# A final semaphore wait carried by its instruction, and both directions of an S5 scan on VectorE

### Which function is being tuned?

```python
for d in range(2):
    ab_re, ab_im, cf_re, cf_im = s5_discretise(a_re[d], a_im[d], log_dt[d])
    ub_re = cf_re * bu_re - cf_im * bu_im
    ub_im = cf_re * bu_im + cf_im * bu_re
    if d == 1:
        ub_re, ub_im = jnp.flip(ub_re, axis=1), jnp.flip(ub_im, axis=1)
    # x[t] = ab * x[t-1] + ub[t], complex
    x_re, x_im = complex_linear_scan(ab_re, ab_im, ub_re, ub_im, x0_re, x0_im)
    finals.append(jnp.stack([x_re[:, -1], x_im[:, -1]], axis=1))
    ...
```

### What was edited?

The helper that emits the waits can hold the last one back; an operation then carries that wait itself, instead of a wait instruction ahead of it. This holds for every operation of PE, ACT, DVE and POOL; DMA issues keep separate waits. In the S5 scan both directions become one set of four DVE operations per step on 128 x 64 elements, and the two products are added to each other before they are added to the state.

```diff
--- before.py
+++ after.py
@@ -73,9 +73,10 @@
                 add((s, v))
         return toks
 
-    def _emit_waits(self, e, toks, skip_own=False):
+    def _emit_waits(self, e, toks, skip_own=False, attach=False):
         eng = self.eng[e]
         seen = self.seen[e]
+        need = []
         for s, v in toks.items():
             if skip_own and s == e:
                 continue
@@ -83,8 +84,14 @@
                 v = max(v, self.cnt[s])
             if seen.get(s, 0) >= v:
                 continue
+            need.append((s, v))
+            seen[s] = v
+        last = None
+        if attach and need:
+            last = need.pop()
+        for s, v in need:
             eng.wait_ge(self.sems[s], v)
-            seen[s] = v
+        return last
 
     def _record(self, tok, reads, writes):
         s, v = tok
@@ -98,8 +105,10 @@
 
     def op(self, e, fn, reads=(), writes=(), inc=True):
         toks = self._collect(reads, writes)
-        self._emit_waits(e, toks, skip_own=(e == 'pe'))
+        last = self._emit_waits(e, toks, skip_own=(e == 'pe'), attach=True)
         ins = fn(self.eng[e])
+        if last is not None:
+            ins._wait_ge(self.sems[last[0]], last[1])
         tok = (e, self.cnt[e] + 1)
         if inc:
             self.cnt[e] += 1
@@ -1127,22 +1136,22 @@
             tap("s5_V%d" % l, VX, 'VX')
             if stop in ('S2', 'S2c'):
                 return
-            ts_ = [A.alloc("ts%d" % i, [16, 2]) for i in range(4)]
+            ts_ = [A.alloc("ts%d" % i, [16, 2, 2]) for i in range(4)]
             for i in range(128):
                 bnd = (i % 32 == 0 and i > 0)
-                for d in range(2):
-                    eng = 'dve' if d == 0 else 'pool'
-                    c1 = (C1r if bnd else C1)[:, :, d, :]
-                    c2 = (C2r if bnd else C2)[:, :, d, :]
-                    xp = VX[:, :, d, :, i]
-                    xsw = VX[:, :, d, ::-1, i]
-                    cur = VX[:, :, d, :, i + 1]
-                    t1, t2 = ts_[2 * d], ts_[2 * d + 1]
-                    k1, k2, kv = 'ts%d' % (2 * d), 'ts%d' % (2 * d + 1), 'VXd%d' % d
-                    cx.op(eng, lambda e: tt_(e, t1, xp, c1, ALU.mult), ['VX', kv, 'C1', 'C1r'], [k1])
-                    cx.op(eng, lambda e: tt_(e, t2, xsw, c2, ALU.mult), ['VX', kv, 'C2', 'C2r'], [k2])
-                    cx.op(eng, lambda e: tt_(e, cur, cur, t1, ALU.add), ['VX', kv, k1], [kv])
-                    cx.op(eng, lambda e: tt_(e, cur, cur, t2, ALU.add), ['VX', kv, k2], [kv])
+                c1 = (C1r if bnd else C1)
+                c2 = (C2r if bnd else C2)
+                xp = VX[:, :, :, :, i]
+                xsw = VX[:, :, :, ::-1, i]
+                cur = VX[:, :, :, :, i + 1]
+                t1, t2 = ts_[0], ts_[1]
+                for kv in ('VXd0', 'VXd1'):
+                    pass
+                cx.op('dve', lambda e: tt_(e, t1, xp, c1, ALU.mult), ['VX', 'VXd0', 'C1', 'C1r'], ['ts0'])
+                cx.op('dve', lambda e: tt_(e, t2, xsw, c2, ALU.mult), ['VX', 'VXd0', 'C2', 'C2r'], ['ts1'])
+                cx.op('dve', lambda e: tt_(e, t1, t1, t2, ALU.add), ['ts0', 'ts1'], ['ts0'])
+                cx.op('dve', lambda e: tt_(e, cur, cur, t1, ALU.add), ['VX', 'VXd0', 'ts0'], ['VXd0'])
+            cx.lastw['VXd1'] = cx.lastw['VXd0']
             tap("s5_X%d" % l, VX, 'VXd0')
             tap("s5_Xb%d" % l, VX, 'VXd1')
             fst = A.alloc("fst", [4, 128])
```

### What does the profiler show before the change?

The page is one execution under the profiler, slowest core; times in us unless marked ns, Lnnn a source line. Parts: engine busy times, 40 slices in busy tenths (PEclk is TensorE's granted clock), DMA queues, the critical chain, the costliest instruction groups (busy, mean ns, idle before and its releaser), DMA issues.

```text
span 3746.8 us, 28222 instructions; the slowest of 8 cores (3712.3 to 3746.8 us)
## 1 busy us (share of the span) xinstructions
PE 1494.2 (40%) x6844; PEld 697.4 (19%) x6844; DVE 1414.1 (38%) x3297; ACT 643.9 (17%) x1316; POOL 396.9 (11%) x1304
## 2 busy tenths in 40 slices
PE   1433323266235510347934331422661445103388
PEld 0211111111023310113411110211110333002133
DVE  0344532211166557132432445122111665671334
ACT  0322222222100000031122121222220001001211
POOL 0000001100000047300000000011000000472000
PEclk8655566555555555568967555655555555555799
DMA  7200030000000000114332000300000000001232
GB/s 144 35 5 5 6 57 0 12 0 0 9 0 1 1 1 1 24 26 64 57 68 36 6 5 4 56 0 12 0 0 9 1 0 1 1 1 24 43 59 68
DMA packets 102945, 78.78 MB, mean 21 GB/s; under 512 B 37872, under 2 KB 96944, under 8 KB 102528
## 3 DMA queue, kind: packets, MB, share of 16 engines
q0 software_dynamic: 56192, 54.84, 9.7%
q1 hardware_dynamic: 46592, 22.16, 2.4%
HBM read 122.89 MB, written 8.91 MB: 35 GB/s over the span
## 4 chain that ended last, share of the span: by engine, by line
PE 31%; DVE 22%; DMA 13%; issue 12%; ACT 10%; POOL 10%; SPq 1%; DVEq 1%; POOLq 0%; ACTq 0%
PE psb L283 25%; DVE sb_s5arena_f L849 8%; POOL sb_s5arena_f L849 7%; PE psb L281 6%; DMA sb_wring<-w_in 4%; ACT sb_PT L757 3%; DVE sb_S L493 2%; DVE sb_sdv L537 1%; DMA sb_wring<-w_ada 1%; DMA sb_s5arena_f<-s_d 1%; SPq L118 1%; DVEq L86 1%; DMA o_s<-sb_s5arena_f 1%; DVE sb_oT L508 1%; DMA sb_rcol<-rcol 1%
## 5 line engine op out<-in xcount | busy, mean ns | idle before, releaser
L849 DVE TENSOR_TENSOR sb_s5arena_f<-sb_s5arena_f 128x32 f32<-128x32 f32 (+4 forms) x1746 | 517.9, 319 | 132.7 <-DVE sb_s5arena_f L849 4.6
L849 POOL TENSOR_TENSOR sb_s5arena_f<-sb_s5arena_f 128x32 f32<-128x32 f32 x1024 | 271.5, 275 | 1330.7 <-DVE sb_s5arena_f L849 1219.1
L283 PE MATMUL psb<-sb_hT,sb_wring 128*128 128x512 bf16 x1280 | 309.5, 392 | 107.0 <-DMA sb_wring<-w_in 98.6
L283 PE MATMUL psb<-sb_ident_f,sb_s5arena_f 128*128 128x128 f32 (+3 forms) x332 | 93.0, 441 | 590.7 <-DVE sb_s5arena_f L849 511.6
L763 DVE RECIPROCAL sb_rden<-psb 128x512 f32<-128x512 f32 x16 | 53.7, 3357 | 391.6 <-PE psb L283 391.6
L281 PE MATMUL psb<-sb_s5arena_f 64*64 64x128 f32 (+1 forms) x768 | 152.5, 444 | 115.7 <-DVE sb_s5arena_f L849 82.3
L283 PEld LDWEIGHTS psb<-sb_ident_f,sb_s5arena_f 128*128 128x128 f32 (+3 forms) x332 | 70.6, 285 | 618.1 <-issue 614.5
L283 PE MATMUL psb<-sb_PT,sb_Vt 128*128 128x512 bf16 x192 | 112.7, 587 | 174.5 <-ACT sb_PT L757 174.5
L283 PEld LDWEIGHTS psb<-sb_hT,sb_wring 128*128 128x128 bf16 x1280 | 125.9, 100 | 273.9 <-issue 137.6
L283 PE MATMUL psb<-sb_wring,sb_hT 128*128 128x512 bf16 (+2 forms) x512 | 106.4, 373 | 173.4 <-DMA sb_wring<-w_in 172.1
L757 ACT ACTIVATE sb_PT<-psb 128x512 bf16<-128x512 f32 x192 | 114.6, 597 | 330.2 <-PE psb L283 330.2
(11 more groups left out here) (241 smaller groups left out, 2158.3 us busy)
## 6 DMA issues: line engine op xcount, KB each, us to landing
sb_wring<-w_in POOLq DMA_DIRECT2D x24, 1024.0 KB, 14.6
sb_wring<-w_ada POOLq DMA_DIRECT2D x12, 1024.0 KB, 15.8
sb_x_sb<-x SPq DMA_DIRECT2D x1, 4096.0 KB, 20.7
sb_wring<-w_out POOLq DMA_DIRECT2D x4, 1024.0 KB, 10.7
y<-sb_x_sb SPq DMA_DIRECT2D x1, 4096.0 KB, 11.7
sb_bada<-b_ada SPq DMA_DIRECT2D x2, 1536.0 KB, 8.4
o_gla<-sb_stg SPq DMA_DIRECT2D x32, 64.0 KB, 1.5
o_ckv<-sb_stgkv SPq DMA_DIRECT2D x16, 128.0 KB, 1.7
```

What stands on the lines that cost most here:

```text
L283: return cx.op('pe', lambda e: e.matmul(out, lhsT, rhs, start=start, stop=stop), reads, writes, inc=inc)
L849: return e.tensor_tensor(out=o, in0=a, in1=b, op=op)
```

### How fast was the old version?

| | |
|---|---|
| time, median of 3 (lowest to highest) | 3755.73 us (3744.86 to 3758.52) |
| profiled execution: time, span of its slowest core | 3747.81 us, 3746.8 us |
| busy in the span: PE, DVE, ACT, POOL | 1494.2, 1414.1, 643.9, 396.9 us |
| chain that ended last: PE, DVE, DMA, issue, ACT, POOL | 31%, 22%, 13%, 12%, 10%, 10% |
| POOL's scan operations: first start in layer 0, last start in layer 1 | 1348.8 us, 3404.0 us |
| granted TensorE clock, mean | 0.595 |

### Did it help?

Change in run time: -8.7%.

| | before | after |
|---|---|---|
| time, median | 3751.61 us (10 runs) | 3427.94 us (9 runs) |
| ratio | | 0.9135 (0.9122 to 0.9148) |
| profiled execution: span of the slowest core | 3746.8 us | 3426.9 us |
| mean granted TensorE clock | 0.595 | 0.602 |

The change saves 324 us, 8.65%. The forecast was 3565 us, 3460 to 3690: the sign was right, and the gain was 1.7 times the 193 us that the sum gave. In some executions the cores of one die show a lower granted clock and the time is longer (one of the nine after the change: 3489.86 us at 0.584); the ratios, and the medians of the experiments, leave out the executions recorded as slow.

What follows compares the result with a forecast made beforehand. The prediction took POOL's direction to set the scan's end, and waits between dependent operations to cost time everywhere. Savings of 62 (merged scan), 31 (scan waits) and 100 us (waits elsewhere) sum to 193, giving 3565 us, range 3460 to 3690.

Steps and rivals of the forecast that it cites:

- the sign: For the whole kernel, the prediction claimed a faster time, with chances of 0.91 faster, 0.05 no change, 0.04 slower.
- the price of a hop: At dependent operations, an attached wait takes off 0.04 us: 31 us over 768 scan steps, 100 us over 2,500 waits elsewhere.
- The merged scan: In each layer's S5 scan, DVE doing both directions takes 160 us: 31 us saved per layer, 62 in all.
- DVE no longer sharing with POOL: In each merged scan, DVE without POOL beside it takes an estimated 15 us less, from about 175 to 160 us.
- an undisturbed operation: On DVE, an uncontended 128x32 operation takes 0.18 us, against 251 ns on average.
- 32 more elements: In DVE's scan operations, doubling the tile from 32 to 64 elements adds 24 ns, at 0.76 ns per element.
- What set the end of the scan: In each layer's scan, POOL's direction ends last: 512 operations in 191.5 us, the copy behind having waited 29.13 us.
- The forecast's way to a slower kernel: In the scan, strided 64-element operations cost nearly twice, attached waits save nothing: scan 215 us, kernel 3800 us; slower had chance 0.04.

### Why the prediction had the sign right and the size wrong

The main cause of the gain is the attached wait. Of the 324 us that the change saved, it saved 240 alone, with the scan left on two engines; the merged scan alone saved 75. What it removes is a separate wait instruction between the update of a semaphore and the start of the operation that needs it, on a chain that is made of thousands of such hops.

**The step that failed is the price of a hop.** The forecast took 0.04 us off each dependent hop, by an estimate out of a gap of 0.10 us, for 768 steps in the scan and some 2,500 elsewhere: 131 us. Measured, a dependent DVE operation starts 0.21 us after its predecessor instead of 0.28, and in the merged scan the attached wait took off 28.4 us per layer for 384 steps, 74 ns each. 3,268 hops at 74 ns would have given 242 us instead of 131, and a total near 3450 us. The number of hops wasn't far off: outside the scans the chain of the slowest core has some 2,170 fewer separate waits after the change, and issue together with the sequencers' pieces fell there from 436 to 202 us (counted in the two traces). That sum is read off the chain and is not itself the time saved: with 5109 wait instructions put back that never wait it rose to 390 us, and the kernel took only 51 us more.

**The price stood in the trace before.** The chain in order of time cuts the 0.10 us between two dependent operations into 0.03 of issue, 0.02 of the wait instruction (DVEq) and 0.04 to 0.05 of issue behind it. The last two belong to the separate instruction, and both went. Other hops gained more than DVE's own: on the chain, a matmul that waits for ACT started 136 ns after the semaphore's update before and 46 ns with the change (medians of some 290 hops), and one that waits for POOL 242 and 135 ns (32 hops). The waits of a whole exchange show it without the chain. MLA's, before and then after (who <- whom: us in total, times, longest):

```profile
ACT sb_PT L757 <- PE psb L283: 330.2, 190, 2.0
...
PE psb L283 <- ACT sb_PT L757: 174.5, 192, 2.2
```

```profile
ACT sb_PT L766 <- PE psb L292: 306.8, 190, 1.9
...
PE psb L292 <- ACT sb_PT L766: 147.1, 192, 2.4
```

With as many waits, ACT waits 23.4 us less for PE and PE 27.4 us less for ACT: 123 and 143 ns in each of the 190 or so turns. These are two views of the same turns, not two savings.

**The merged scan: right in the sum, by two sizes that made up for each other.** The forecast had it at 160 us per layer with separate waits; with the merge alone it took 161.3. It took 15 us for DVE no longer sharing with POOL; with POOL's direction left out, DVE's 512 operations took 139.9 us instead of 162.7, so 22.8 us (18.3 in the mean of both layers on the eight cores). The 0.18 us that it gave for an undisturbed operation is that of casts with one input; the scan's own operations took 213 ns without POOL. It took 24 ns for 32 more elements, from the slope between forms that also differ in how far apart their elements lie; the mean operation went from 213 to 255 ns, 42 ns, or 21.4 us per scan. Three of the four operations of a step took 53 to 55 ns more and the third only 5: since the change it adds the two products to each other, whose elements lie side by side, and no longer one of them to the state, whose elements lie 129 words apart. Alone, the merged scan saved 75 us where the forecast had 62, and 61 of them lie in the two scans. The Trainium skill (SBUF — State Buffer, section "SBUF: two separate sides") says that DVE with two SBUF inputs and a GpSimd operation that reads SBUF lock a shared pair of ports against each other; the trace agrees that POOL slows DVE, 263 against 213 ns, and no run here shows whether the lock is the reason or what POOL loses by it.

**What set the end of the scan** was read rightly: POOL, by 29 us. The attached wait alone left it so (POOL's direction 166.5 us, the copy behind it waiting 41 us), so the merge was still worth 85 us on top of it (3512.9 less 3427.9).

**The rivals.** The forecast's way to a slower kernel was 64-element operations at nearly twice the cost of 32 and an attached wait that saves nothing. Neither happened: 255 ns in the operation, 260 from start to start. That the gain comes from fewer instructions as such is refuted by putting back 5109 wait instructions that never wait: 51 us of the time came back. Nor does it come only from waits for other engines: with only own-engine waits attached the kernel took 3524 us, so these are worth about 153 us and the waits for other engines about 96.

**What stays open**: where the 51 us of the instructions that never wait lie, apart from 11 us in MLA's softmax, where such an instruction stands between ACT's wait for PE and the operation; and how the price of a hop divides between engines outside the scan, where the per-hop figures are read off the chain and were not tested one by one.

### What carries over to other kernels?

Where a chain is made of short dependent operations, look at what lies between the end of one and the start of the next in the chain of waits: a sequencer piece with issue on both sides is a separate wait instruction, and letting the operation carry its last wait takes away the piece and the issue behind it, here 70 ns between two DVE operations and 90 to 107 ns into PE. Multiply by the hops on the chain, own-engine waits included, rather than by the instructions of the program. Let an operation carry the wait that ends last: this helper carries whichever comes last in its list, and in MLA's softmax that is ACT's wait for itself, while the one for PE stays separate. On the chain of the changed kernel ACT still starts 82 ns after an update by PE, but 23 ns after one by DVE (medians of 272 and 201 hops); 272 times the difference is 16 us, an estimate of what is left there, which was not tested. Two engines that split small operations are not worth two: here one DVE doing both halves (161.3 us) beat DVE and POOL side by side (191.5) with the waits unchanged, since POOL took 374 ns for each of its 512 operations and DVE's were slowed beside it.

### What did the runs show of the hardware that was not expected?

- A wait that an engine puts on its own last result is dear when it is an instruction of its own: 74 ns per step in the scan, more than 32 further elements in each operation cost (42 ns in the mean). The Trainium skill (VectorE: DVE Perf Modes, section "The DRAIN you can't avoid") reports a chain of eight copies that took the same with a semaphore after each as with one at the end, so that the semaphore cost nothing; here it differs, since dependent 128x32 operations start 0.28 us apart with a separate wait, 0.21 with a carried one, and independent ones 0.09. Taken for waits in general, that report would have had the attached wait save nothing.
- Beside POOL on the same tile DVE's operation took 263 ns in layer 0 of the slowest core, and 213 without POOL. POOL's lasted 276 ns in the kernel before and 279 with the attached waits, where DVE ran at another pace beside it; POOL alone was not run.
- A wait instruction that never has to wait cost 0.3 us in a scan of 512 operations, where it stands ahead of the wait that counts, and about 57 ns a turn in MLA's softmax, where it stands behind it (2.21 us a turn without it, 2.27 with it).
